# The sample's probability-value product with both key/value heads in one matmul

## What was changed

One matmul now takes both key/value heads of a sequence: V's 128 columns against the 64 columns of probabilities. Its output fills 128 partitions by 64 columns, and only the two diagonal halves are meant (head 0's partitions with head 0's columns, head 1's with head 1's). Sixteen sequences then fill two banks, 5 and 0. The readers take each bank in two halves of 64 partitions, and the first bank is read before the last product is done. The order of banks of the output projection and the waits that go with it are moved, since bank 0 is now in use for longer, and Vn is packed to 64 columns a head.

```diff
-    Vn = sb("Vn", 35368, [16, 2, 66], BF16)
+    Vn = sb("Vn", 35368, [16, 2, 64], BF16)
...
-    WBANK = [7] * 16 + [(0, 1, 2, 4, 7)[i_ % 5] for i_ in range(48)]
+    WBANK = [7] * 16 + [(1, 2, 4, 7, 0)[i_ % 5] for i_ in range(48)]
     SBANK = (3, 6, 5)
+    SPB = (5, 0)
...
+    def sample_half(part, kvh):
+        rows = slice(64 * kvh, 64 * kvh + 64)
+        return rows, ps[SPB[part]][rows].rearrange("p (b k c t) -> p k c b t", b=8, k=2, c=8)[:, kvh]
...  # VectorE
-        e.wait_ge(at_pv, NS)
-        e.tensor_tensor(OSG.rearrange("p c (b t) -> p c b t", t=4), ps[5].rearrange("p (b c t) -> p c b t", b=16, c=8),
-                        gA.unsqueeze(2).unsqueeze(3).broadcast_to([128, 8, 16, 4]), ALU.mult).then_inc(sm_g, 1)
+        for part in range(2):
+            e.wait_ge(at_pv, NP + 2 * part + 2)
+            for kvh in range(2):
+                rows, got = sample_half(part, kvh)
+                i = e.tensor_tensor(OSG[rows].rearrange("p c (b t) -> p c b t", t=4)[:, :, 8 * part:8 * part + 8, :], got,
+                                    gA[rows].unsqueeze(2).unsqueeze(3).broadcast_to([64, 8, 8, 4]), ALU.mult)
+            i.then_inc(sm_g, 1)
...  # ScalarE
-        out_evict(15)
-        e.wait_ge(sm_g, 1)
-        e.activation(SQS.rearrange("p (c b t) -> p c b t", c=8, b=16), ps[5].rearrange("p (b c t) -> p c b t", b=16, c=8),
-                     AF.Square).then_inc(sm_sq, 1)
+        for part in range(2):
+            e.wait_ge(sm_g, part + 1)
+            for kvh in range(2):
+                rows, got = sample_half(part, kvh)
+                x = e.activation(SQS[rows].rearrange("p (c b t) -> p c b t", c=8, b=16)[:, :, 8 * part:8 * part + 8, :], got, AF.Square)
+            x.then_inc(sm_sq, 1)
+            if part == 0:
+                out_evict(15)
...  # TensorE, values(t) of a sample slot
+                if qb == 2:
+                    e.wait_ge(at_mx, mx_before(NP + 3))
                 for i in range(2):
-                    for j in range(4):
-                        b_, kvh = 2 * (2 * qb + i) + j // 2, j % 2
-                        hp = slice(kvh * 64, kvh * 64 + 64)
-                        out = ps[5][hp, b_ * 32:(b_ + 1) * 32]
-                        e.matmul(out, Vc[:, b_, hp], PTs[t % 2][:, i * 128 + 32 * j:i * 128 + 32 * j + 32], start=True, stop=False)
-                        x = e.matmul(out, Vn[0:4, b_, kvh, 0:64], PTs[t % 2][0:4, 256 + i * 128 + 32 * j:256 + i * 128 + 32 * j + 32],
-                                     start=False, stop=True)
+                    for j in range(2):
+                        b_ = 2 * (2 * qb + i) + j
+                        out = ps[SPB[qb // 2]][:, (b_ % 8) * 64:(b_ % 8 + 1) * 64]
+                        e.matmul(out, Vc[:, b_, :], PTs[t % 2][:, i * 128 + 64 * j:i * 128 + 64 * j + 64], start=True, stop=False)
+                        x = e.matmul(out, Vn[0:4, b_, :, :].rearrange("p k d -> p (k d)"),
+                                     PTs[t % 2][0:4, 256 + i * 128 + 64 * j:256 + i * 128 + 64 * j + 64], start=False, stop=True)
...  # TensorE, out_group(it)
-            elif it >= 20:
-                e.wait_ge(wo_sq, 16 if it == 20 else it - 4)
+            elif it == 19:
+                e.wait_ge(wo_sq, 16)
+            elif it == 20:
+                e.wait_ge(sm_g, 2)
+                e.wait_ge(sm_sq, 2)
+            elif it > 20:
+                e.wait_ge(wo_sq, it - 4)
...  # TensorE, the sum of squares, and ffn1(G)
-                    e.wait_ge(sm_sq, 1)
+                    e.wait_ge(sm_sq, 2)
...
-                e.wait_ge(wo_sq, 60 + (G + 2) % 5)
+                e.wait_ge(wo_sq, (61, 62, 63, 64, 60)[G])
```

More of the change, by code:

```diff
@@ L423, in sp @@
         for b_ in range(16):
-            e.dma_start(out=Vn[0:4, b_, :, :], in_=V[b_ * 4:(b_ + 1) * 4, 8, :, :]).then_inc(ld_vn, 16)
+            e.dma_start(out=Vn[0:4, b_, :, :], in_=V[b_ * 4:(b_ + 1) * 4, 8, :, 0:64]).then_inc(ld_vn, 16)
         e.wait_ge(in_ev, G_FM - N_V + 8)
```

## The computation

```python
def attention_sample(q, k, v, cache_k, cache_v, rel_table, sinks):
    kk = jnp.concatenate([cache_k, k], axis=1)      # 128 + 4 positions
    vv = jnp.concatenate([cache_v, v], axis=1)
    ...
    out = sink_attend(q, kk, vv, rel_bias(dist, rel_table), valid, sinks)

def sink_attend(q, k, v, bias, valid, sinks):
    logits = jnp.einsum('...qkgd,...jkd->...kgqj', q, k) * scale + bias
    ...
    probs = p / (jnp.sum(p, axis=-1, keepdims=True) + jnp.exp(sink - m))
    return jnp.einsum('...kgqj,...jkd->...qkgd', probs, v)   # <- this product, for the sample

# then: merged = concat([rmsnorm(attn_out, g_attn_out), ...]);  merged @ w_out
```

## Where the time went without the edit

| | |
|---|---|
| time, median of 3 (lowest, highest) | 1616.91 us (1614.34, 1618.8) |
| the profiled execution's own time | 1609.53 us |
| span of its slowest core (core 7) | 1607.7 us |
| spans of the 8 cores | 1586.7 to 1607.7 us |
| TensorE busy, share of the span | 1459.7 us, 91% |
| VectorE, ScalarE busy | 617.1 us, 461.7 us |
| sample product: matmuls on each of its two lines | 32 and 32, from 500.5 to 525.0 us |
| OSG product on VectorE | once, 690 ns, at 525.3 us |

### Its profile

One profiled execution on the slowest core, in us unless ns is written; L12 is line 12 of the kernel. 1 busy time (PEld: TensorE's weight loads), 2 busy tenths in 40 slices (PEclk: granted clock), 3 DMA queues, 4 the chain that ended last, 5 costly groups with the idle time before them and its releaser, 6 DMA issues.

```text
span 1607.7 us, 32274 instructions; the slowest of 8 cores (1586.7 to 1607.7 us)
## 1 busy us (share of the span) xinstructions
PE 1459.7 (91%) x12020; PEld 862.8 (54%) x12020; DVE 617.1 (38%) x1522; ACT 461.7 (29%) x1001; POOL 154.0 (10%) x189
## 2 busy tenths in 40 slices
PE   2359799998899898999999999999999999999995
PEld 0138686556655774744444444444444444444584
DVE  0032474449763556411012423423413323323467
ACT  2354433446663476512311010010010010010044
POOL 1001132101010000000000000000000000000033
PEclk9999899995699999999999999999999999999998
DMA  9999998989992949694453463464364364356359
GB/s 209 230 166 165 138 174 136 161 123 167 163 163 45 198 99 229 172 168 81 79 96 63 79 105 59 74 106 68 65 106 77 56 106 79 61 98 132 54 66 158
DMA packets 107702, 191.83 MB, mean 119 GB/s; under 512 B 10352, under 2 KB 27616, under 8 KB 107552
## 3 DMA queue, kind: packets, MB, share of 16 engines
q0 software_dynamic: 79936, 152.58, 59.9%
q1 hardware_dynamic: 27616, 37.20, 8.0%
HBM read 317.12 MB, written 18.31 MB: 209 GB/s over the span
## 4 chain that ended last, share of the span: by engine, by line
PE 78%; DMA 12%; DVE 4%; issue 2%; ACT 2%; SPq 0%; DVEq 0%; ACTq 0%; POOL 0%; POOLq 0%
PE ps L1601 29%; PE ps L1589 27%; PE ps L1294 5%; PE ps L1501 5%; PE ps L1372 4%; DMA ring<-wada_u 4%; DMA ring<-win_u 2%; DMA fring<-wff_u 2%; DMA xc<-xT 2%; DMA XT<-xT 1%; PE ps L1262 1%; PE ps L1364 1%; DVE tmpa L587 1%; PE ps L1436 1%; PE ps L1483 0%
## 5 line engine op out<-in xcount | busy, mean ns | idle before, releaser
L1601 PE MATMUL ps<-HID,fring 128*128 128x512 bf16 (+3 forms) x3200 | 480.7, 311 | 0.0
L1601 PEld LDWEIGHTS ps<-HID,fring 128*128 128x128 bf16 x3200 | 251.7, 98 | 220.7
L1589 PE MATMUL ps<-MTA,fring 128*128 128x512 bf16 (+2 forms) x1600 | 271.5, 313 | 6.9 <-DMA fring<-wff_u 5.2
L1191 ACT ACTIVATE rl<-ps 128x512 f32<-128x512 f32 (+2 forms) x200 | 85.7, 459 | 660.9 <-PE ps L1589 660.4
L1589 PE MATMUL ps<-GU,fring 128*128 128x512 bf16 (+2 forms) x1600 | 269.0, 311 | 0.0
L903 DVE TENSOR_TENSOR ACC<-ps,ACC 128x512 f32<-128x512 f32 (+2 forms) x352 | 173.2, 516 | 226.5 <-PE ps L1601 225.6
L849 DVE TENSOR_TENSOR HID<-rl 128x512 bf16<-128x512 f32 (+2 forms) x192 | 92.9, 512 | 356.0 <-ACT rl L1191 356.0
L1589 PEld LDWEIGHTS ps<-MTA,fring 128*128 128x128 bf16 x1600 | 126.0, 98 | 122.8 <-issue 10.4
L1589 PEld LDWEIGHTS ps<-GU,fring 128*128 128x128 bf16 x1600 | 125.9, 98 | 115.2 <-issue 0.8
L502 POOL DMA_DIRECT2D fring<-wff_u x64 | 47.4, 741 | 715.0 <-PE ps L1601 364.1
L1262 PE MATMUL ps<-siluT,ring 128*128 128x17 bf16 x1280 | 39.5, 173 | 44.3 <-DMA ring<-wada_u 43.7
(11 more groups left out here) (215 smaller groups left out, 1356.8 us busy)
## 6 DMA issues: line engine op xcount, KB each, us to landing
fring<-wff_u POOLq DMA_DIRECT2D x64, 1024.0 KB, 8.8
ring<-wada_u POOLq DMA_DIRECT2D x40, 1024.0 KB, 19.4
ring<-win_u POOLq DMA_DIRECT2D x10, 1024.0 KB, 15.3
ring<-wout_u POOLq DMA_DIRECT2D x10, 1024.0 KB, 17.8
XT<-xT SPq DMA_DIRECT2D x16, 608.0 KB, 36.0
fring<-wada_u POOLq DMA_DIRECT2D x8, 1024.0 KB, 8.7
xc<-xT SPq DMA_DIRECT2D x16, 256.0 KB, 17.2
xc<-xT SPq DMA_DIRECT2D x32, 128.0 KB, 8.9
```

The lines of the kernel that those rows point to most:

```text
L1191: e.activation(rl[G % 2][:, 0:n], ps[FBANK[(1, G)]][:, 0:n], AF.Relu).then_inc(f1_a, 1)
L1589: i = e.matmul(ps[FBANK[(1, G)]][:, 0:n], w[:, kc, j % 2, :], tiles_of(MTA if kc < 8 else MTG, kc % 8, (o, n)), start=kc == 0, stop=kc == 15)
L1601: i = e.matmul(ps[FBANK[(2, G)]][:, 0:n], w[:, k8, (m % 4) * 128:(m % 4 + 1) * 128], HID[:, (g * 8 + k8) % 16, o:o + n], start=k8 == 0, st ...
```

## A guess before measuring

TensorE was taken as the limit around the change, loads of xc as the bound behind it; 3.5 to 4.2 us saved less 0.5 us gave 3.4 us net and 1613.4 us, range 1607.5 to 1619.5.

## Measured

Run time stayed within half a per cent, down by 0.44%.

| | before | after |
|---|---|---|
| median of eight executions (lowest, highest, without the one left out) | 1614.5 us (1610.63, 1618.8) | 1606.84 us (1604.91, 1610.35) |
| ratio, 95% interval | | 0.9956 (0.9940 to 0.9972) |
| span of the slowest core, profiled execution | 1607.7 us (core 7) | 1603.4 us (core 5) |
| first to last start of the product with the cached rows, median core | 21.1 us | 16.7 us |
| last such start to the first feed-forward matmul, median core | 81.7 us | 81.7 us |

The changed kernel is faster, by 0.28 to 0.60%; 0.44% of 1614.5 us is 7.1 us (the medians differ by 7.7 us; the ratio is the better estimate). The times before were taken again beside those after, which is why their median is 1614.5 and not 1616.91 us.

What follows compares the result with a forecast made beforehand.

Steps and rivals of the forecast that it cites:

- Main cause: Sample slots 32 to 35, probability-value product: halving sixteen matmuls to eight gives back 0.9 to 1.05 us a slot, 3.5 to 4.2 us.
- Price of a matmul: Probability-value product on TensorE: the number of matmuls costs, not their columns; 0.13 to 0.155 us each, 1.05 to 1.24 us a slot.
- The row that I took the upper price from: Nearest row, a transpose alternating between a full and a narrow operand: 0.15 us to the next start.
- The granted clock: Earlier groups might shift the granted clock, a way to end slower, near 1623 us; slower had chance 0.09.
- The 0.5 us taken off: After the last product: halved VectorE products and squares lengthen the chain by 0.4 us; 0.5 us off, 3.4 us net.
- the loads of the input, issued at the last product, bind the stage behind: Loads of xc, issued when the last product is done, start earlier by the full gain, which should reach the end.
- over 0.3% faster: Whole kernel: faster by over 0.3% had chance 0.28, within 0.3% had 0.63.

## Review

### Why the prediction was right in kind and too small in size

The prediction was 1613.4 us, 3.5 us under the time before, as 3.5 to 4.2 us saved on TensorE less 0.5 us for a longer chain behind it; measured were 1606.84 us, 7.1 us (4.5 to 9.7) under the time before of the same sessions.

- **Main cause, right.** The gain is the shorter probability-value block in the four sample slots: 1.05 us and not 2.12 us, and 16.7 us and not 21.0 us from the first to the last product on cores whose clock did not fall. With the two-head matmul alone split again, and the banks, halved readers and waits left as changed, the kernel took 1606.92 us beside 1607.01 us of the kernel before, ratio 1.0001 (0.9991 to 1.0011), where the changed kernel beside the same runs had 0.9962 (0.9946 to 0.9978).

- **Price of a matmul: the lower end was right, the reason half.** I said that the number of matmuls costs, 0.13 to 0.155 us each, as loads of a 128-row and a 4-row operand take turns. It was 0.13 us at full width too, so the four slots gave 4.3 us. But the number is not what costs; the taking turns is. With the old sixteen narrow matmuls only put in order, eight with 128 rows and then eight with 4, a block took 0.53 us and the kernel had ratio 0.9962 (0.9949 to 0.9976), as much as the change. The 0.13 us is the price of each change between a 128-row and a 4-row stationary operand; the change gains because it halves these from sixteen to eight a slot. That each matmul adds to what the one before it wrote is not the reason: such a pair with 128 rows in both stands 0.03 us apart. The row that I took the upper price from shows the same cost for another change: transposes whose stationary operands have 128 rows and in turn 128 and 4 columns stand 0.15 us apart, and 0.06 us where all have 128 columns. The Trainium skill, page "TensorEngine Tiling (Array Packing)", section "Key Properties", says that changing the tiling mode, not just the tile, drains the engine; this trace agrees: 0.13 us apiece where the height changes each time, 0.02 us where only the column half does.

- **The granted clock: the step that failed.** The sum put the clock at nothing; I took a shift of it only as a way to become slower, near 1623 us. But the time is that of the slowest core, and the kernel before lost clock in these very slots on two of its eight cores, the slowest among them: 24.3 us and not 21.0 us from the first to the last product, granted clock 0.83 in two stretches of 10 us. I read the price of a matmul from that core and not its clock. With blocks of 1.05 us or shorter (the changed kernel twice, and the narrow matmuls put in order) none of 24 cores fell there; with blocks of 2.1 us, 5 of 28 cores in four profiles; with each pair issued three times, blocks of 3.15 us, all eight, and the kernel was 10.5 us slower than the changed one and not by the 8.4 us of the added matmuls. TensorE was at 2.4 GHz before each fall and at 1.2 GHz in it, and it was busy for 9.66 to 10.00 us of each such 10 us: before a fall it ran blocks of tiny matmuls between full groups. The Trainium skill, page "TensorE: Matmul & The Clock Gate", section "What's actually happening", says that the gate is set by how busy the engine has recently been; the share of busy time in these traces does not show the difference, and no run here can show what the gate counts.

- **The 0.5 us taken off: against my own argument, and too small to see.** The longer chain of halved products and squares is real: 5.06 us and not 4.59 us from the last product to the group that reads MTA, with a wait of 0.42 us for the square of the previous group inside it. I charged it to the end, though the same forecast said that the loads of the input, issued at the last product, bind the stage behind. They are issued 0.27 us after the last product starts, before and after. From the last product to the first feed-forward matmul the median core took 81.7 us in both, which fits no charge; the mean core took 81.8 us before and 82.4 us after, and cores differ by up to 4.8 us, so that these traces can't tell 0.5 us from nothing. Without the charge the sum would have been 3.9 us, and 4.3 us with the measured block.

- **What stays open.** 4.3 us of the 7.1 us (6.1 us when both kernels were run once more side by side) are shown in the slots. In that second comparison the mean of the eight cores' spans fell by 4.8 us (3.3 to 6.0) and the slowest core's by 6.2 us (4.3 to 8.3). An estimate for the mean core: 4.3 us, and 0.4 us for the falls (five cores of 28 with 1.7 to 3.4 us each), 4.7 us. So the average closes, and what lies beyond it has to do with which core is slowest. That the falls in these slots supply it is likely and not shown: both intervals of the kernel's time, 4.5 to 9.7 us and 3.5 to 8.7 us, reach down to about 4.3 us, 0 of 24 cores against 5 of 28 is thin by itself, and with each pair of the changed kernel issued twice, which brings the blocks back to 2.1 us, one of eight cores fell and two executions took 1605.59 and 1605.99 us beside 1608.84 us of the kernel before.

- **The range.** Its lower end, 1607.5 us, missed the median by 0.7 us, and over 0.3% faster, which came, had a chance of 0.28. The kernel before ran 2.4 us faster in the joint runs than in the three that the forecast started from, and that alone is more than the 0.7 us; the rest of the difference between 3.5 and 7.1 us is the 0.5 us, the block at the lower end of its price, and some 2 to 3 us that the sum had no term for.

### What to carry to other kernels

When small matmuls stand 0.13 us apart, look at whether their stationary operands change shape from one to the next before counting them: reordering them cost nothing here and gained as much as a full-width rewrite. A chain that ends in front of a stage bound by a load is charged only if the load waits for it too. Work that keeps TensorE occupied with tiny pieces should be read on every core, with its clock, before a gain of the typical core is taken for that of the slowest.

### What the runs showed of the hardware that was not expected

- A 128-column stationary operand with 64 moving columns costs the same as a 64-column one with 32, 0.13 us, as long as the heights alternate between 128 and 4 rows; at one height narrow matmuls start about 0.02 us apart.
- At one height of 128 rows, alternating widths of 128 and 4 columns cost too: transposes stand 0.15 us apart, and 0.06 us at one width.
- In these slots the granted clock fell on none, some or all of the cores (0 of 24, 5 of 28, 8 of 8) as the blocks of tiny matmuls grew from at most 1.05 to 2.1 to 3.15 us, though TensorE shows as busy for 9.66 to 10.00 us of each 10 us with a fall.
